# Reordering the routing of a mixture-of-experts layer: one comparison over both token tiles, weight splits moved, the first expert begun on half of its input

### What is the reference?

```python
def moe_ffn(x, w_router, w_gu, w_down):
    logits = (x @ w_router).astype(jnp.float32)
    top_val, top_idx = lax.top_k(logits, TOP_K)          # TOP_K = 2
    top_w = jax.nn.softmax(top_val, axis=-1)
    combine = jnp.sum(jax.nn.one_hot(top_idx, N_EXPERTS, dtype=jnp.float32) * top_w[..., None], axis=-2)
    combine = combine.astype(x.dtype)
    y = jnp.zeros_like(x)
    for e in range(N_EXPERTS):                           # 8 experts, D_FF_EXPERT = 3584
        y = y + combine[..., e:e + 1] * swiglu(x, w_gu[e], w_down[e])
    return y
...
        h = rmsnorm(x, g_ffn[i])
        if i % 2 == 0:
            x = x + swiglu(h, ffn_w_gu[i // 2], ffn_w_down[i // 2])
        else:
            x = x + moe_ffn(h, moe_w_router[i // 2], moe_w_gu[i // 2], moe_w_down[i // 2])
```

### Which lines change?

- `block_norm` of the norm ahead of the router splits the first expert chunk on ScalarE before the second tile's transposes are rounded, and on VectorE after that tile's rows; the two splits that lay between the router product and the logits go.
- The pairwise comparison is done for both tiles in one instruction each; the row maximum and its subtraction come after the selection. The split of `p` (`p_lo`) comes before the counts are read; on ScalarE `pTh` comes before the Exp.
- Slots and `Pm` come before the combine weights; the overflow count comes as a whole before the first half's split (`tokens_lo(0)`); the splits of the second and third chunk come after `tokens_lo(0)` and `tokens_lo(1)`.
- TensorE runs 3 filler matmuls ahead of the counts and 2 ahead of the gather (each shows as two passes), begins the experts after the first half (`m_ev` at 1 instead of 2), and loads `over` after the 8 experts instead of before.

```diff
@@ block_norm on ScalarE
                 root(k, 1)
+                if n == N_FFN1:
+                    hi_to(C_MOE + 1)
                 for h in range(2):
                     xT_hi(n, 1, h)
@@ ScalarE
             block_norm(N_FFN1, 5, U_FFN1)
             hi_to(C_MOE + 2)
             warm(ACT.Exp)
-            act.wait_ge(lg_done, 1)
-            nc.scalar.activation(rt[:, 0, :, :], rt[:, 0, :, :], ACT.Exp).then_inc(lge_done, 1)
             act.wait_ge(pT_ps, 2)
             nc.scalar.activation(pTh[:, :, :], ps[:, 2, :].rearrange("p (k s) -> p k s", k=2), ACT.Copy)\
                 .then_inc(pTh_done, 1)
+            act.wait_ge(lg_done, 1)
+            nc.scalar.activation(rt[:, 0, :, :], rt[:, 0, :, :], ACT.Exp).then_inc(lge_done, 1)
             hi_to(C_MOE + 3)
@@ block_norm on VectorE
                 rows_of(n, 1, xn_done)
+                if n == N_FFN1:
+                    lo_to(C_MOE + 1)
                 for h in range(2):
                     xT_lo(n, 1, h)
@@ VectorE
             block_norm(H_WO, C_WO + 3, N_FFN1, 5)
-            lo_to(C_MOE + 1)
             dve.wait_ge(pe_used, C_RT + 1)
             v.tensor_copy(lgT[:, :], ps[0:E, 0, 0:S]).then_inc(lgT_done, 1)
-            lo_to(C_MOE + 2)
             dve.wait_ge(lg_ps, 1)
             link(v.tensor_copy(lg[:, :, :], ps[:, 0, 0:TB * E].rearrange("p (t e) -> p t e", t=TB)))
             top, total = rt[:, 5, 0, 0:TB], rt[:, 5, 1, 0:TB]
+
+            rank = rt[:, 1, :, :]
+            li = lg[:, :, :].unsqueeze(2).broadcast_to([P, TB, E, E])
+            lj = lg[:, :, :].unsqueeze(3).broadcast_to([P, TB, E, E])
+            earlier = lower8.unsqueeze(1).broadcast_to([P, TB, E, E])
+            link(v.tensor_tensor(cmpa[:, :, :, :], li, lj, ALU.is_gt))
+            link(v.tensor_tensor(cmpb[:, :, :, :], li, lj, ALU.is_equal))
+            link(v.tensor_tensor(cmpb[:, :, :, :], cmpb[:, :, :, :], earlier, ALU.mult))
+            link(v.tensor_tensor(cmpa[:, :, :, :], cmpa[:, :, :, :], cmpb[:, :, :, :], ALU.add))
+            link(v.tensor_reduce(rank, cmpa[:, :, :, :], AX.X, ALU.add))
+            v.tensor_scalar(sel[:, :, :], rank, 2.0, None, ALU.is_lt).then_inc(sel_done, 1)
             link(v.tensor_reduce(top, lg[:, :, :], AX.X, ALU.max))
             v.tensor_tensor(rt[:, 0, :, :], lg[:, :, :], top.unsqueeze(2).broadcast_to([P, TB, E]), ALU.subtract)\
                 .then_inc(lg_done, 1)
-
-            rank = rt[:, 1, :, :]
+            p_lo(2, 2)
+            dve.wait_ge(sel_done, 1)
+
+            dve.wait_ge(cnt_ps, 1)
+            slot = rt[:, 3, :, :]
+            link(v.scalar_tensor_tensor(slot, ps[:, 1, 0:TB * E].rearrange("p (t e) -> p t e", t=TB), 1.0,
+                                        sel[:, :, :], ALU.add, ALU.mult))
+            link(v.tensor_scalar(slot, slot, -1.0, None, ALU.add))
+            link(v.tensor_copy(posit[:, :, 1:1 + E], slot))
+
             for t in range(TB):
-                li = lg[:, t, :].unsqueeze(1).broadcast_to([P, E, E])
...
-            link(v.tensor_reduce(rank, cmpa[:, :, :, :], AX.X, ALU.add))
-            v.tensor_scalar(sel[:, :, :], rank, 2.0, None, ALU.is_lt).then_inc(sel_done, 1)
-            dve.wait_ge(sel_done, 1)
+                last = v.tensor_scalar(Pm[:, t, :], iota, posit[:, t, 1:2], None, ALU.is_equal)
+            last.then_inc(p_ready, 1)
+
             dve.wait_ge(lge_done, 1)
             comb = rt[:, 2, :, :]
...
             link(v.tensor_copy(combo[:, :, 1:1 + E], comb))
-            dve.wait_ge(cnt_ps, 1)
...
-            for t in range(TB):
-                last = v.tensor_scalar(Pm[:, t, :], iota, posit[:, t, 1:2], None, ALU.is_equal)
-            last.then_inc(p_ready, 1)
-            lo_to(C_MOE + 3)
-            p_lo(2, 2)
...
             link(v.tensor_scalar(over_p, over_p, -float(P), None, ALU.add))
-            dve.wait_ge(xeh_done, 1)
-            tokens_lo(0)
             link(v.tensor_tensor(part, by_item(comb), by_token(pick), ALU.mult))
...
             v.tensor_copy(metai[:, :], meta[:, :]).then_inc(meta_done, 1)
+            dve.wait_ge(xeh_done, 1)
+            tokens_lo(0)
+            lo_to(C_MOE + 2)
             dve.wait_ge(xeh_done, 2)
             tokens_lo(1, 6)
+            lo_to(C_MOE + 3)
@@ TensorE
             p_T(2, 2)
+            keep_warm(3, 3)
 
             pe.wait_ge(sel_done, 1)
...
+            keep_warm(3, 2)
             pe.wait_ge(p_ready, 1)
             gather(0)
             gather(1, 6)
             pe.wait_ge(pTl_done, 2)
             pe.wait_ge(tokid_done, 1)
-            pe.wait_ge(meta_done, 1)
-            over = nc.tensor.value_load(metai[0:1, 0:1], min_val=0, max_val=3)
...
-                pe.wait_ge(m_ev, i7 + 2)
+                pe.wait_ge(m_ev, i7 + 1)
                 c = 0
...
             with pe.Fori(0, E) as i:
                 item_body(i, True)
+            pe.wait_ge(meta_done, 1)
+            over = nc.tensor.value_load(metai[0:1, 0:1], min_val=0, max_val=3)
             with pe.If(over > 0):
                 with pe.Fori(0, over) as k:
                     item_body(k + E, False)
```

More of the change, by code:

```diff
@@ L1446, in _ @@
             last.then_inc(p_ready, 1)
-            lo_to(C_MOE + 3)
-            p_lo(2, 2)
+            dve.wait_ge(lge_done, 1)
+            comb = rt[:, 2, :, :]
+            link(v.tensor_tensor(comb, rt[:, 0, :, :], sel[:, :, :], ALU.mult))
+            link(v.tensor_reduce(total, comb, AX.X, ALU.add))
+            link(v.reciprocal(total, total))
+            link(v.tensor_tensor(comb, comb, total.unsqueeze(2).broadcast_to([P, TB, E]), ALU.mult))
+            link(v.tensor_copy(combo[:, :, 1:1 + E], comb))
             def tokens_lo(half, bank=7):
```

### What does the profiler show before the change?

How to read it: one execution, slowest core, us unless ns; L and a number is a source line. 1 busy time by engine, 2 the same in 40 slices (tenths; PEclk the granted TensorE clock), 3 DMA queues, 4 the chain that set the end, 5 groups by cost and what they waited for, 6 DMA issues and landing times.

```text
span 1575.6 us, 21582 instructions
## 1 busy us (share of the span) xinstructions
PE 1534.5 (97%) x8051; PEld 1299.5 (82%) x8051; DVE 1242.1 (79%) x1127; ACT 1028.8 (65%) x971; POOL 27.9 (2%) x39
## 2 busy tenths in 40 slices
PE   7899999999999799999999999999999999999997
PEld 7889999989988688888888888888888888888885
DVE  6864545568686698898898898898898888889886
ACT  5743434356564477777777776787786777777774
POOL 1000000010000100000000000000000000000000
PEclk9999999999999899999999999999999999999999
DMA  9559855555501499999999999999999999999970
GB/s 302 204 126 210 303 183 181 180 153 194 171 28 54 149 343 381 352 353 371 352 353 377 355 344 374 366 344 364 368 342 360 374 348 352 378 348 349 378 286 27
DMA packets 209374, 448.23 MB, mean 284 GB/s; under 512 B 9307, under 2 KB 53691, under 8 KB 209324
## 3 DMA queue, kind: packets, MB, share of 16 engines
q1 hardware_dynamic: 204780, 431.41, 77.4%
q0 software_dynamic: 4112, 15.34, 4.2%
q10 hardware_dynamic: 432, 0.79, 0.2%
HBM read 442.26 MB, written 5.24 MB: 284 GB/s over the span
## 4 chain that ended last, share of the span: by engine, by line
PE 87%; DVE 6%; DMA 3%; ACT 2%; issue 1%; SPq 1%; DVEq 0%; ACTq 0%
PE ps L1579 23%; PE ps L1581 23%; PE ps L1580 23%; PE ps L1608 3%; PE ps L1610 3%; PE ps L1609 3%; DMA raw<-in_ffn_w_gu_dram 2%; PE ps L2069 2%; DVE wlo L988 1%; DMA raw<-in_rg_w_in_dram 1%; ACT whi L594 1%; PE ps L1892 1%; PE ps L1597 1%; PE ps L1953 1%; PE ps L1590 1%
## 5 line engine op out<-in xcount | busy, mean ns | idle before, releaser
L988 DVE TENSOR_TENSOR wlo<-raw,whi 128x2048 fp32r<-128x2048 f32 x409 | 931.8, 2281 | 242.1 <-ACT whi L594 239.7
L594 ACT ACTIVATE whi<-raw 128x2048 fp32r<-128x2048 f32 x409 | 780.0, 1909 | 361.2 <-PE ps L1581 258.4
L1579 PE MATMUL ps<-whi,xeh 128*128 128x512 f32 x896 | 359.1, 401 | 1.6 <-DVE xel L1451 1.6
L1581 PE MATMUL ps<-whi,xel 128*128 128x512 f32 x896 | 354.3, 395 | 0.0
L1580 PE MATMUL ps<-wlo,xeh 128*128 128x512 f32 x896 | 353.9, 395 | 0.0
L1581 PEld LDWEIGHTS ps<-whi,xel 128*128 128x128 f32 x896 | 168.5, 188 | 40.8
L1579 PEld LDWEIGHTS ps<-whi,xeh 128*128 128x128 f32 x896 | 168.4, 188 | 39.5 <-issue 1.8
L1580 PEld LDWEIGHTS ps<-wlo,xeh 128*128 128x128 f32 x896 | 168.6, 188 | 38.0
L1579 PE MATMUL ps<-whi,hth 128*128 128x512 f32 x448 | 178.5, 398 | 0.0
L1608 PE MATMUL ps<-xTh,whi 128*128 128x256 f32 x608 | 174.2, 287 | 3.8 <-DVE xTl L1047 1.5
L1581 PE MATMUL ps<-whi,htl 128*128 128x512 f32 x448 | 177.2, 395 | 0.0
(11 more groups left out here) (303 smaller groups left out, 1493.7 us busy)
## 6 DMA issues: line engine op xcount, KB each, us to landing
raw<-in_moe_w_gu_dram SPq DMA_DIRECT2D x224, 1024.0 KB, 5.3
raw<-in_moe_w_down_dram SPq DMA_DIRECT2D x112, 1024.0 KB, 5.3
raw<-in_ffn_w_gu_dram SPq DMA_DIRECT2D x24, 1024.0 KB, 6.1
raw<-in_ffn_w_down_dram SPq DMA_DIRECT2D x12, 1024.0 KB, 4.9
raw<-in_rg_w_in_dram SPq DMA_DIRECT2D x8, 1024.0 KB, 13.2
raw<-in_ple_w_gate_dram SPq DMA_DIRECT2D x8, 1024.0 KB, 5.0
raw<-in_rg_w_out_dram SPq DMA_DIRECT2D x4, 1024.0 KB, 13.1
raw<-in_nsa_w_q_dram SPq DMA_DIRECT2D x4, 1024.0 KB, 5.3
```

The source lines that it names most:

```text
L594: nc.scalar.activation(whi[:, n % SPL, 0:width], raw[:, n % RAW, 0:width], ACT.Copy)\
L988: v.tensor_tensor(wlo[:, n % SPL, 0:width], raw[:, n % RAW, 0:width], whi[:, n % SPL, 0:width].bitcast(F32), ALU.subtract).then_inc(lo_don ...
L1579: mm(to, sh, mh_, start=start, stop=False)
L1581: return mm(to, sl, mh_, start=False, stop=stop)
```

### How long did it take before?

| what | value |
|---|---|
| median of 3 runs | 1575.65 us (1575.03 to 1576.40) |
| the profiled execution: its own time / span in the profile | 1577.43 us / 1575.6 us |
| PE busy | 1534.5 us, 97% of the span |
| PEld, DVE, ACT busy | 82%, 79%, 65% |
| share of the chain that ended last on PE | 87% |
| DMA, mean over the span | 284 GB/s |
| mean granted TensorE clock | 0.984 |

### Faster or slower?

The kernel needs nearly the same time, 0.38% less.

The changed kernel takes 1570.01 us (median of 9 runs, 1567.56 to 1573.82); beside it the kernel before took 1575.65 us again (median of 9). The ratio is 0.9962, 95% interval 0.9952 to 0.9972, which is 4.4 to 7.6 us.

The account below looks back on a forecast made before the run. The prediction took TensorE to bound the experts: first expert matmul near 534.3 instead of 541.22, about 7 us earlier, less 0.5 us late load and 0.3 us stalls, net about 6 us: 1569.6 us, range 1567.3 to 1572.6.

Parts of the forecast that it names:

- An earlier start of the experts carries through to the end: Expert matmuls: bound by TensorE, idle only 1.6 us in all, so starting about 7 us earlier should end them earlier.
- small stalls: Splits of the next two chunks should just keep up; small stalls were allowed 0.3 us of loss.
- Splits out of the chain and the comparison in one go: Routing chain on VectorE: moving two splits out gains about 1.8 us, fewer comparison steps and the later maximum another 1.0 us.
- The clock stays up: Counts and gather: shorter gaps and fillers hold TensorE's clock, about 1 us off the counts, nearly 3 us off the gather.
- VectorE's list (combine weights and overflow count) becomes the limit: From gather start near 529.2: VectorE's list takes about 4.2 us, then 0.9 us to the first expert matmul.
- Should the clock fall, a gain of only 4 us: Fallback case ahead of the experts: if the clock falls all the same, the gain is about 4 us.
- TensorE's late load of the overflow count gives back 0.5 us: Behind the experts: TensorE's load of the overflow count, moved there, costs about 0.5 us of the gain.

### Why was the prediction right in its time, and which steps of it missed?

The forecast was 1569.6 us; it took 1570.01 us. The main cause of the 5.6 us is that the chain ahead of the experts got shorter: counted from the second tile's square root in the norm ahead of the router, the last step that is the same in both kernels, the first expert matmul comes 18.65 us after it instead of 25.93 us. By the two traces these 7.28 us are 2.25 for VectorE's weight splits taken out of the chain, 1.05 for the shorter comparison, 2.15 for a clock that was up longer (counts 1.02, gather 1.13), and 1.84 because TensorE starts on half of the tokens and no longer waits behind the gather; 0.96 us are given back behind the experts. Two of these were also run: with the two splits put back alone, the stretch grew by 3.17 us and 3.6 us were left of the gain in time; with TensorE waiting for both halves of the tokens again, the first expert matmul came 2.05 us later behind the gather and 3.3 us of gain were left. The parts overlap, since with the longer chain the clock also fell earlier: about 0.9 of the 3.17 us are that.

- An earlier start of the experts carries through to the end: right. First to last expert matmul took 992.32 us before and 992.33 us after. The 0.3 us allowed for small stalls did not appear.
- Splits out of the chain and the comparison in one go: right in mechanism, the first mis-sized. The forecast was 1.8 us, with 0.5 us for a later rounding of the second tile already counted; the logits came 2.25 us earlier. The copy of the transposed logits came 0.51 us earlier, as it had itself waited for a split, and the rounding ended only 0.2 us later. From logits to selection it was 1.04 us less, forecast 1.0, though a comparison over both tiles took 0.29 us instead of 0.22, about a third longer where a tenth was put down.
- The clock stays up, so that the counts lose about 1 us and the gather nearly 3: this step failed in its second half. The counts went from 2.42 to 1.40 us, but the clock fell to 0.50 inside the gather, which took 5.46 us instead of the 3.7 or so forecast. In the ten microseconds before the gather TensorE still paused four times, for 1.29, 0.51, 0.84 and 0.73 us; with these pauses closed by more fillers, all but 0.39 us, the clock stayed at 1.00 and the gather took 3.84 us. Without any fillers the clock fell inside the counts and the first expert matmul came 0.94 us later. The Trainium skill, "TensorE: Matmul & The Clock Gate", Part 1 on the clock gate, gives the engine's clock as 1.2 GHz when the gate is cold and 2.4 GHz when it is warm; the trace agrees, with granted clocks of 0.50 and 1.00 outside the stretches that hold a switch.
- VectorE's list (combine weights and overflow count) becomes the limit: this step failed with the one before. About 5.1 us were forecast from the gather's start to the first expert matmul, and it was 5.22 us, but by luck: that is the slower gather, which the first expert matmul followed without a wait, 0.6 us after the first half's low part was ready. With more fillers and the clock held up, the list was the limit as forecast, and took 4.72 us. Gather and list are nearly of one length, so the fall of the clock cost only 0.44 us of start.
- Should the clock fall, a gain of only 4 us: mis-sized. It fell, and the traces show 6.3 us. The forecast took off about 2 us for a fall; it cost 0.44 us as it fell inside the gather, and 0.94 us more without fillers, where it fell inside the counts.
- TensorE's late load of the overflow count gives back 0.5 us: right in mechanism, mis-sized; from the last expert matmul to the scatter it took 4.17 us instead of 3.21, 0.96 us more. With the load put back ahead of the experts this tail shrank by 0.67 us and the start came only 0.23 us later, so by the traces this part of the change costs rather than earns; the times (1568.75 us with the load put back) do not resolve it.

The misses went in both directions and stayed small: the logits came 0.45 us better than forecast, the stalls 0.3 us better, the gather 1.8 us worse but nearly hidden beside the list, the tail 0.46 us worse. That the sum comes within half a microsecond of the time is therefore in part luck. What stays open: what the comparison alone earns in time was read from the two traces and not run by itself, and how much of the 2.15 us of clock comes from the fillers and how much from the shorter pauses rests on one execution of each kernel.

### What carries over to other kernels?

Ahead of a long stretch that one engine bounds, every microsecond of a serial chain counts in full; look there for work of the chain's engine that is only in line, not in need, such as a 2.3 us split between two copies of 0.41 and 0.15 us. Before pricing a slow step, ask what else ends at the same place: here the gather, most of it at half clock, lay beside a list on VectorE of nearly the same length, so curing it alone made the gather 1.6 us shorter and the start only 0.44 us earlier. A register load moved behind a loop is not free: here it cost 0.97 us there and about 0.2 us behind the gather.

### What did the runs show of the hardware?

- The clock fell while TensorE was busy. In the kernel after it was still 1.00 when the gather began, after four pauses of 0.51 to 1.29 us in the ten microseconds before, and fell 0.9 us into it; in the kernel before it fell at about 528.6, in the pause that had begun at 525.1.
- It can fall twice within some ten microseconds: with TensorE waiting for both halves of the tokens it was 0.50 from 528 on, 1.00 again from about 535, and 0.50 again under the first expert chunk, which cost 1.57 us of expert time in that execution.
- Waiting for a value and reading it into TensorE's registers held up the first matmul behind the loop by 0.97 us (1.27 us from matmul to matmul instead of 0.30), although the value had lain ready for nearly a millisecond. In the other four traces with the read at this place TensorE stood idle for 0.84 to 1.16 us there, in the one with the read ahead of the experts for 0.21 us.
